# The opening of a second transformer layer, on eight tiles of x times the product of two norm gains, with the token scale applied to the products

### Which function is being tuned?

```python
def first_block(x, ...):
    ...
        x = x + hier_moe(h, w_group[l], b_group[l], w_expert[l], b_expert[l], w_gate_up[l], w_down[l])
    return rmsnorm(x, norm_final)              # x * rsqrt(mean(x*x) + 1e-6) * norm_final

def second_block(x, ...):
        h = rms_norm(x, norm_mix_pre[l])
        m = hybrid_mixer(h, ...)
        x = x + rms_norm(m, norm_mix_post[l])
...
def hybrid_mixer(h, ...):
    z = h @ w_in                               # 1024 x (384 + 256 + 64 + 2048 + 2048)
    c_q, c_kv, k_r, u_glu, gate_logits = jnp.split(z, IN_OFFSETS, axis=-1)
    q = (rms_norm(c_q, q_norm) @ w_uq)...
    c_kv_n = rms_norm(c_kv, kv_norm)
    k_rope = apply_rope(k_r, cos, sin)
    ...                                        # causal attention; convolution over a * sigmoid(b), from u_glu
```

### What was edited?

- `gain34` is the product of the two gains (`norm_final` and `norm_mix_pre_2`). The halves `hpV` are made from x times `gain34`, without the token scale of either norm, tile by tile behind the last additions of the experts.
- The six low-rank tiles and the first two tiles of the convolution's input are products with `hpV`; VectorE multiplies their results by `r34`, the row of the two norms' scales together. The first two tiles' products are dealt in the order high, low weights, low halves.
- The squares of both norms (x, and x times `norm_final`) go to sixteen tiles on ScalarE and are folded on VectorE in halves (four tiles, two, one), instead of one chain of additions and the Gram products; TensorE sums and spreads them inside the fourth and fifth tile.
- The scaled halves `hpN`, which all later products use, are made behind that, and the first norm's x (needed by the residual) behind the third and fourth fill tile.
- The first slab of weights no longer waits for the further expert blocks' slabs, and PE, ACT and DVE read the count ahead of the expert blocks.

The diff, with removed bodies (they stand above) and unchanged lines left out in part:

```diff
@@ -1729,6 +1731,9 @@
...
+                if bb == 1:
+                    nf, g4 = (vec[:, VCOL[n_]:VCOL[n_] + 8] for n_ in ("norm_final", "norm_mix_pre_2"))
+                    e.go.tensor_tensor(gain34, nf, g4, ALU.mult).then_inc(*e.inc(dv, "gain34"))
...
@@ -1745,11 +1750,13 @@
             e.go.dma_start(posi2, bass.AP(tensor=src.tensor, offset=src.offset, ap=[[0, P], [1, 512]])
                            ).then_inc(*e.inc(in_pos, 2, 16))
-        def if_more(e, body, mine):
+        def extra_blocks(e):
             e.wait_ge(*dv("eidi"))
+            return e.go.value_load(eidi[0:1, 16:17], min_val=0, max_val=16)
+        def if_more(e, v, body, mine):
             was, seen = [s.n for s in mine], dict(e.passed)
-            v = e.go.value_load(eidi[0:1, 16:17], min_val=0, max_val=16)
             with e.go.If(v > 0):
                 body(e)
             with e.go.Else():
@@ -1760,38 +1767,76 @@
...
+        n3 = Norm("n3", 8, D, tm[0], None, roots[0], ps[7])
+        n4 = Norm("n4", 8, D, tm[6], None, roots[1], ps[6])
+        hpV = (at("hpv_hi", YO + 8 * KB, [P, 8, 512], F32R), at("hpv_lo", 128 * KB, [P, 8, 512], F32R))
+        squares = (at("sq3", 64 * KB, [P, 8, 512]), at("sq4", 112 * KB, [P, 8, 512]))
+        r34, r3row = tm[5], tm[4]
+        def extra_added(e):
+            e.wait_ge(*dv(("xm", NB - 1, 7)))
         def back_act(e):
+            def square(n, k0, k1):
+                for k in range(k0, k1):
+                    e.go.activation(squares[n][:, k, :], x[:, k, :], ACT.Square, scale=(1.0, vcol("norm_final", k))[n]
+                                    ).then_inc(*e.inc(ev, ("sq34", n, k)))
+            e.wait_ge(*dv("gain34"))
+            e.tile_end = fill_t[15]
+            act_hi(e, qk_t[0])
             for k in range(8):
...
+                e.wait_ge(*dv(("xm", NMAIN - 1, k)))
+                e.go.activation(hpV[0][:, k, :], x[:, k, :], ACT.Copy, scale=gain34[:, k:k + 1]).then_inc(*e.inc(ev, ("hpV", k)))
+            act_hi(e, qk_t[1])
+            square(0, 0, 8)
+            square(1, 0, 3)
+            act_hi(e, qk_t[2])
+            square(1, 3, 8)
+            e.go.activation(col[:, 1:2], eps, ACT.Sqrt).then_inc(*e.inc(own_a))
+            act_hi(e, qk_t[3])
             act_root(e, n3)
...
+            e.wait_ge(*mm(("n4", "sum")))
+            e.go.activation(roots[1], n4.bank[:, 0:NT], ACT.Copy, scale=1.0 / D).then_inc(*e.inc(ev, "mean4"))
+            act_hi(e, qk_t[4])
+            e.wait_ge(*dv("mean4"))
+            e.go.activation(r2, roots[1], ACT.Sqrt, bias=eps).then_inc(*e.inc(ev, "root4"))
+        def back_dve(e):
+            def fold(n, acc):
+                q = squares[n]
+                e.wait_ge(*ev(("sq34", n, 7)))
+                e.go.tensor_tensor(q[:, 0:4, :], q[:, 0:4, :], q[:, 4:8, :], ALU.add).then_inc(*e.inc(own_v))
+                e.wait_ge(*e.last)
+                e.go.tensor_tensor(q[:, 0:2, :], q[:, 0:2, :], q[:, 2:4, :], ALU.add).then_inc(*e.inc(own_v))
+                e.wait_ge(*e.last)
+                e.go.tensor_tensor(acc[:], q[:, 0, :], q[:, 1, :], ALU.add).then_inc(*e.inc(dv, (("n3", "n4")[n], "add", 7)))
+            e.conv = e.inputs = 0
+            e.tile_end = fill_t[15]
+            dve_lo(e, qk_t[0])
             for k in range(8):
...
+                e.wait_ge(*ev(("hpV", k)))
+                e.go.scalar_tensor_tensor(out=hpV[1][:, k, :], in0=x[:, k, :], scalar=gain34[:, k:k + 1],
+                                          in1=hpV[0][:, k, :].bitcast(F32), op0=ALU.mult, op1=ALU.subtract).then_inc(*e.inc(dv, ("hpV", k)))
+            dve_lo(e, qk_t[1])
+            fold(0, n3.acc)
+            dve_lo(e, qk_t[2])
+            fold(1, n4.acc)
+            dve_lo(e, qk_t[3])
+            e.go.memset(ureg[:, :, 0:30], 0.0).then_inc(*e.inc(dv, "pad2"))
             dve_recip(e, n3)
...
+            e.wait_ge(*e.last)
+            e.wait_ge(*ev("mean4"))
+            e.go.tensor_tensor(roots[1], roots[1], roots[0], ALU.mult).then_inc(*e.inc(own_v))
+            e.wait_ge(*e.last)
+            e.go.tensor_tensor(roots[1], roots[1], roots[0], ALU.mult).then_inc(*e.inc(dv, "mean4"))
+            e.wait_ge(*ev("root4"))
+            e.go.reciprocal(r2, r2).then_inc(*e.inc(own_v))
+            e.wait_ge(*e.last)
+            e.go.tensor_tensor(roots[1], r2, roots[0], ALU.mult).then_inc(*e.inc(dv, ("n4", "recip")))
+            dve_lo(e, qk_t[4])
@@ -1835,6 +1880,7 @@
...
+        slabs[K0].before = max(moe_w[h_][0][0] for h_ in range(2 * NMAIN) if GU_SLOT[h_ % RING] == slabs[K0].slot)
...
@@ -1854,40 +1900,83 @@
             e.go.dma_start(cw, a["conv2T"]).then_inc(*e.inc(in_cw, "cw", 16))
         def p2_pe(e):
...
+            def part(g, w, v, k0, k1, arrived):
+                t = qk_t[g]
+                e.wait_ge(*(hi(("hi", t)) if w == 0 else lo(("lo", t))))
+                for k in range(k0, k1):
+                    if arrived is not None:
+                        e.wait_ge(*arrived(k))
+                    i = e.go.matmul(ps[g][:], pair_of(t)[w][:, k, :], hpV[v][:, k, :], start=(w, v, k) == (0, 0, 0),
+                                    stop=(w, v, k) == (0, 1, 7))
+                if (w, v, k1) == (0, 1, 8):
+                    i.then_inc(*e.inc(mm, ("tile", t)))
+            def sums34(k):
+                if k == 4:
+                    pe_sum(e, n3)
+                    pe_sum(e, n4)
+                return dv(("hpV", k))
+            def rows34(k):
+                if k == 1:
+                    pe_spread(e, n4)
+                    pe_spread(e, n3)
+                return dv(("hpV", k))
+            part(0, 0, 0, 0, 8, lambda k: ev(("hpV", k)))
+            part(0, 1, 0, 0, 8, None)
+            part(1, 0, 0, 0, 8, None)
+            part(0, 0, 1, 0, 8, lambda k: dv(("hpV", k)))
+            part(1, 1, 0, 0, 8, None)
+            part(1, 0, 1, 0, 8, None)
+            pe_tile(e, qk_t[2], ps[2][:], hpV)
+            pe_tile(e, qk_t[3], ps[3][:], hpV, sums34)
+            pe_tile(e, qk_t[4], ps[4][:], hpV, rows34)
+            pe_tile(e, qk_t[5], ps[5][0:64, :], hpV)
+            e.wait_ge(*ev("r34"))
             pe_sum(e, n_q)
...
+            e.wait_ge(*dv(("p2", 0)))
+            pe_tile(e, fill_t[0], ps[0][:], hpV)
+            e.wait_ge(*ev("r3row"))
             pe_sum(e, n_kv)
...
             pe_spread(e, n_q)
+            e.wait_ge(*dv(("p2", 1)))
+            pe_tile(e, fill_t[1], ps[1][:], hpV)
             pe_spread(e, n_kv)
...
+            e.wait_ge(*dv(("p2", 5)))
             products(e, ps[4][0:64, :], [(sw64[0:64, 0:64], tm[7][0:64, :])], "swkr")
...
+            for j in range(2, P2_FILL):
+                e.wait_ge(*dv(("p2", j)))
+                pe_tile(e, fill_t[j], ps[j][:], hpN, (lambda k: dv(("hpN", k))) if j == 2 else None)
+        def hpn_u(k):
+            return tm[1 + k % 2]
         def p2_act(e):
...
+            def high(k0, k1):
+                for k in range(k0, k1):
+                    e.wait_ge(*dv(("hpN", "u", k)))
+                    e.go.activation(hpN[0][:, k, :], hpn_u(k)[:], ACT.Copy).then_inc(*e.inc(ev, ("hpN", k)))
+            def square(N, k, g):
+                e.wait_ge(*dv(("p2", g)))
+                act_square(e, N, k, qk_dst[g])
+            e.wait_ge(*mm(("n4", "row")))
+            e.go.activation(r34[:], n4.bank[:], ACT.Copy).then_inc(*e.inc(ev, "r34"))
+            act_hi(e, qk_t[5])
+            e.wait_ge(*mm(("n3", "row")))
+            e.go.activation(r3row[:], n3.bank[:], ACT.Copy).then_inc(*e.inc(ev, "r3row"))
+            for g in range(3):
+                square(n_q, g, g)
+            act_hi(e, fill_t[0])
+            square(n_kv, 0, 3)
+            square(n_kv, 1, 4)
+            high(0, 3)
+            act_hi(e, fill_t[1])
+            act_root(e, n_q)
+            high(3, 8)
+            act_hi(e, fill_t[2])
             act_root(e, n_kv)
             for j in range(P2_FILL):
                 fill_act(e, j)
@@ -1897,12 +1986,17 @@
             if j % 2 == 0:
                 e.wait_ge(*mm(("tile", fill_t[j])))
                 e.wait_ge(*dv(("fill", j - 1)))
+                if j == 0:
+                    e.wait_ge(*dv(("scaled", 0)))
                 e.go.activation(sig_of(j)[:], fill_bank(j)[:], ACT.Tanh, scale=0.5).then_inc(*e.inc(ev, ("fill", j)))
             act_hi(e, fill_t[j] + 2)
         def fill_dve(e, j):
             m = j // 2
+            if j < 2:
+                e.wait_ge(*mm(("tile", fill_t[j])))
+                e.go.tensor_tensor(fill_bank(j)[:], fill_bank(j)[:], r34[:], ALU.mult).then_inc(*e.inc(dv, ("scaled", j)))
             dve_lo(e, fill_t[j] + 2)
             if j % 2:
                 while e.conv < 32 * (m - 1):
@@ -1910,6 +2004,8 @@
                 e.wait_ge(*ev(("fill", j - 1)))
                 e.wait_ge(*mm(("tile", fill_t[j])))
                 e.wait_ge(*dv(("cv", m - 2, 30)))
+                if j == 1:
+                    e.wait_ge(*dv(("scaled", 1)))
```

(94 more changed lines are left out.)

### What did one profiled run look like?

The page is one execution under the profiler, slowest core; times in us unless marked ns, Lnnn a source line. Parts: engine busy times, 40 slices in busy tenths (PEclk is TensorE's granted clock), DMA queues, the critical chain, the costliest instruction groups (busy, mean ns, idle before and its releaser), DMA issues.

```text
span 2789.3 us, 30210 instructions
## 1 busy us (share of the span) xinstructions
PE 2634.7 (94%) x12176; PEld 1984.3 (71%) x12176; DVE 1513.1 (54%) x2825; ACT 1028.9 (37%) x1763; POOL 15.3 (1%) x20
## 2 busy tenths in 40 slices
PE   7989998889997999899999999989899999999998
PEld 6867777634446566678778888767678778778786
DVE  6257756467664589865354444675543233344534
ACT  5344445321113223224333233357743244432222
POOL 0000000000000000000000000000000000000000
PEclk9889999989998999999999999999999999999999
DMA  5411101399964100213212222212123323113120
GB/s 156 90 36 48 31 31 61 124 398 415 425 274 136 48 23 23 91 61 121 91 60 91 92 90 92 76 61 76 61 85 96 91 61 106 61 61 121 61 91 31
DMA packets 179967, 296.03 MB, mean 106 GB/s; under 512 B 26224, under 2 KB 122992, under 8 KB 171632
## 3 DMA queue, kind: packets, MB, share of 16 engines
q1 hardware_dynamic: 176304, 282.52, 29.1%
q0 software_dynamic: 2304, 8.39, 0.7%
q10 hardware_dynamic: 1216, 3.15, 0.3%
HBM read 288.79 MB, written 4.19 MB: 105 GB/s over the span
## 4 chain that ended last, share of the span: by engine, by line
PE 60%; DVE 5%; ACT 4%; issue 1%; DVEq 0%; ACTq 0%
PE ps L317 16%; PE ps L319 16%; PE ps L318 16%; PE ps L325 7%; PE ps L2016 2%; DVE ps L1941 1%; PE ps L331 1%; PE ps L384 1%; PE ps L340 1%; PE ps L2113 1%; PE ps L2043 0%; ACT L2837 0%; ACT L2819 0%; DVE t L355 0%; DVE arena L2601 0%
## 5 line engine op out<-in xcount | busy, mean ns | idle before, releaser
L303 DVE TENSOR_TENSOR ws0l<-w,ws0h 128x1024 fp32r<-128x1024 f32 (+1 forms) x125 | 135.7, 1085 | 133.3 <-ACT ws0h L295 131.6
L303 DVE TENSOR_TENSOR ws1l<-w,ws1h 128x1024 fp32r<-128x1024 f32 (+2 forms) x125 | 134.9, 1079 | 134.5 <-ACT ws1h L295 134.4
L295 ACT ACTIVATE ws1h<-w 128x1024 fp32r<-128x1024 f32 (+2 forms) x125 | 117.3, 938 | 147.9 <-PE ps L319 142.3
L303 DVE TENSOR_TENSOR ws2l<-w,ws2h 128x1024 fp32r<-128x1024 f32 (+1 forms) x93 | 104.6, 1125 | 99.0 <-ACT ws2h L295 99.0
L295 ACT ACTIVATE ws0h<-w 128x1024 fp32r<-128x1024 f32 (+1 forms) x125 | 117.9, 943 | 103.7 <-PE ps L319 103.7
L1941 DVE SCALAR_TENSOR_TENSOR ps<-arena,ps 128x512 f32<-128x512 f32 x224 | 150.9, 747 | 0.0
L325 PE MATMUL ps<-arena 128*128 128x512 f32 (+11 forms) x440 | 136.3, 486 | 1.6 <-ACT t L762 1.1
L340 PE MATMUL ps<-con,t 128*128 128x128 f32 (+1 forms) x556 | 103.9, 285 | 30.3 <-DVE t L2611 7.2
L317 PE MATMUL ps<-hpc_hi,ws2h 128*128 128x512 f32 x312 | 124.2, 398 | 1.5 <-issue 1.5
L340 PEld LDWEIGHTS ps<-con,t 128*128 128x128 f32 (+1 forms) x556 | 69.1, 142 | 77.9 <-issue 22.5
L317 PE MATMUL ps<-hpc_hi,ws1h 128*128 128x512 f32 x304 | 120.9, 398 | 2.1 <-DVE merged L1166 1.1
(11 more groups left out here) (589 smaller groups left out, 6250.8 us busy)
## 6 DMA issues: line engine op xcount, KB each, us to landing
w<-in_w_gate_up SPq DMA_DIRECT2D x32, 2048.0 KB, 16.1
w<-in_w_in SPq DMA_DIRECT2D x39, 1024.0 KB, 5.5
w<-in_w_down SPq DMA_DIRECT2D x32, 1024.0 KB, 13.1
w<-in_w_ff SPq DMA_DIRECT2D x16, 2048.0 KB, 8.3
w<-in_w_in SPq DMA_DIRECT2D x12, 2048.0 KB, 8.4
w<-in_w_in SPq DMA_DIRECT2D x48, 512.0 KB, 5.3
w<-in_w_branch SPq DMA_DIRECT2D x6, 2048.0 KB, 8.0
w<-in_w_out SPq DMA_DIRECT2D x4, 2048.0 KB, 7.9
```

The source lines that it names most:

```text
L295: A_(e).activation(pair_of(t)[0], tiles[t][1], ACT.Copy).then_inc(*e.inc(hi, ("hi", t)))
L303: e.go.tensor_tensor(p[1], tiles[t][1], p[0].bitcast(F32), ALU.subtract).then_inc(*e.inc(lo, ("lo", t)))
```

### How long did it take before?

| | us |
|---|---|
| median of 3 runs | 2792.74 (2783.76 to 2795.12) |
| the profiled execution's own time | 2791.26 |
| its span in the profile | 2789.3 |
| TensorE busy (share of the span) | 2634.7 (94%) |
| VectorE busy | 1513.1 (54%) |
| ScalarE busy | 1028.9 (37%) |
| TensorE's share of the chain that ended last | 60% |

### What was predicted before the run?

A serial chain of two norms and a split was taken to bound the kernel while TensorE waits; 27 us sooner at the sixth tile minus a 3 us wait gives 24 us, so 2769 us, 8 in 10 between 2757 and 2785.

### What happened to the run time?

The kernel now needs 0.76% less time.

| | before | after |
|---|---|---|
| median, us | 2791.83 (11 runs, 2783.76 to 2807.14) | 2767.93 (11 runs, 2764.86 to 2782.45) |
| ratio, 95% interval | | 0.9924 (0.9909 to 0.9939) |
| span of the profiled execution, us | 2789.3 | 2765.1 |
| from the end of the last addition to x to attention's first product, us | 838.69 to 935.77: 97.1 | 837.49 to 911.44: 73.9 |

The kernel got faster: the ratio of all runs gives 0.76% of its time (21 us), with an interval of 0.61 to 0.91% (17 to 25 us), and the medians differ by 23.9 us. In the two profiles the seam between the blocks is 23.1 us shorter; 1.2 us of the difference of the spans (24.2) were there before the last addition, whose end lay anywhere from 836.67 to 842.41 in the profiles of this case.

A forecast was written before the change was run, and what follows sets the result against it.

The forecast's parts named there:

- What bounded the seam: Between the experts' last addition to x and the first low-rank product, two norms and a split stand while TensorE waits.
- The sum to the sixth tile: In the low-rank products, the fourth tile starts at 858 and the sixth ends at 880 against 906.8, 27 us sooner.
- The fold of one norm's squares: On VectorE ahead of the fourth low-rank tile, each of two folds takes an estimated 4.3 us.
- VectorE's queue alone: Ahead of the fourth tile, VectorE's low and weight halves last to about 847, folds and two more weight halves to 858.
- The stretch behind it: From the sixth tile's end to attention's first product, 29 us before: c_q's recip comes late, TensorE waits perhaps 3 us.
- The multiplication for the residual: Behind the low-rank tiles, it should hide behind attention's first products of 4.37 us.
- Reading the count early "should cost nothing": Ahead of the expert blocks, the early read should cost nothing, since the engines wait for gathered tokens there anyway.
- The rival of the clock: TensorE's clock stays at half speed through all ten tiles of small pieces, adding 55 us, 2824 us; slower 0.04.

### Why was the prediction right, and which of its terms were off?

The forecast was 2769 us, 24 us less than before; measured were 2767.93 us and, by the medians, 23.9 us. That the two agree within 0.1 us is chance: the interval of the ratio reaches from 17 to 25 us, and in the seam a gain 0.6 us larger than forecast and a loss 1.5 us larger partly cancel.

**What bounded the seam.** The forecast said that two norms and a split stand between the experts and the first product of the second block's projections while TensorE waits, and that the new opening takes them off the path. This is the main cause, and it was shown by undoing it: with the norms' sums and rows put back in front of the products, and the new halves, squares, folds and early loads kept, the kernel took 2783.94 us, 16 of the 24 us more. The distance from the last addition to x to attention's first product, 97.1 us before and 73.9 after the change, was 89.6 us there.

**The sum to the sixth tile.** Forecast: the fourth low-rank tile starts at 858 us of the span and the sixth ends at 880, 27 us sooner than before; the profile shows 857.26 and 877.85, which is 27.6 us sooner, counted from the last addition to x. The fold of one norm's squares was estimated at 4.3 us, and its three additions end 4.3 us behind the first one's start (2.28, 1.23 and 0.69 us). The path, though, was not VectorE's queue alone, as the forecast had it: it runs through TensorE's first 32 products (9.23 us) and ScalarE's last squares to the second fold. VectorE was idle only 0.53 us in front of that fold, so the two readings give the same time.

**The stretch behind it.** Forecast: from the sixth tile's end to attention's first product 3 us longer, all of it a wait for the reciprocal of c_q's norm; the profile shows 33.6 us (877.85 to 911.44) against 29.1, so 4.5 longer. This is the term that was too small. The wait itself is only 1.2 us; some 0.8 us are no loss, as c_q's sum stood ahead of the sixth tile before; and behind the wait the row of c_q took 2.01 us instead of about 1 and four products 0.4 us each instead of 0.23, with a granted clock of 0.83 between 880 and 890, which the forecast had not counted. The multiplication for the residual did hide, as forecast: it ends at 913.8, and VectorE's next work for attention came at 918.95, released by TensorE.

**The step that was left out.** The forecast's sum took it for granted that the weights were there when the experts' last additions ended. With the first slab's early load undone the kernel took 2780.38 us, 12.4 more, as ScalarE's queue begins with a weight half and stood 14.5 us idle for the load. In the old opening the same early load, with the early count, gave nothing (2791.08 us against 2790.88). The two losses of 12.4 and 16 us overlap and must not be added: without early weights no product can start under the norms.

**Reading the count early "should cost nothing".** It cost nothing, and in the profile it also gained, which the forecast had not seen: with the count read again at the branch the first product came 0.9 us later behind the experts' last one (3.94 against 3.08 us), and attention 2.1 us later. That run's one time was 2766.94 us, no longer than the changed kernel's, so whether any of it reaches the end of the kernel was not settled.

**The rival of the clock.** The forecast's case for slower was a clock that stays at half speed (1.2 GHz) through the small pieces. It did not: between 860 and 880 the granted clock was 1.00 (0.74 before), TensorE being busy for 19.93 of 20 us. Within the seam it was low only behind two waits: 0.50 between 840 and 842, after TensorE had stood idle for 3.1 us behind the experts, and 0.52 between 888 and 890, behind the 1.2 us for c_q. Nor is the clock what gained most. In the old kernel with sixteen products added, whose results nobody reads, the granted clock was 0.97 between 850 and 860 (0.65 before) and 0.83 between 860 and 870 (0.70); the stretch from the first norm's sum to the sixth tile shrank by 3.7 us only (61.2 to 57.5), while the kernel itself got slower, 2794.76 us, because the added products delayed the sum by 8 us. The clock fell back to 0.50 there between 862 and 864; with it full throughout, an estimate from the rate of the products behind 866 is 6.3 us, against 23.1 for the whole seam. Where the norms' sums and rows were put back in front of the products, some 3.7 of the 16 us lost came through the clock too: the sums and rows took 7.5 us at a granted clock of 0.50, against 3.8 at 1.00.

The Trainium skill's page "TensorE: Matmul & The Clock Gate" (Part 1) gives the start-to-start time of products of 512 columns as 426.7 ns at 1.2 GHz and 215.7 ns at 2.4 GHz. The trace agrees within 0.02 us: 0.43 us where the granted clock was 0.52 (888 to 890), and 0.23 us where it was 1.00.

### What carries over to other kernels?

A norm's token scale commutes with the matrix product behind it. Where TensorE waits for a norm, multiply the unscaled input and scale the product; the price is the scaling of every product until a scaled input is made off the path. An opening moved forward needs all its inputs forward: a load that was worth nothing behind the old wait was worth 12 us once the wait had gone, so test the parts both alone and undone from the whole. A higher clock should be bought with useful products: the eleven added ones cost 8 us and won 3.7 (fewer were not tried).

### What did the runs show of the hardware that was not expected?

TensorE stood idle for 3.1 us at a branch that it does not take into the further blocks, with the count read ahead of the blocks and the first operands ready (the first half of x was there at 834.0, the product started at 838.37). The profile names the last half of x (838.35) as what ended this wait, but the product needs only the first: with the early load of the first weights undone it started at 849.29, and the last half ended at 853.44. With the count read at the branch the gap was 3.9 us, and 4.6 us in the old kernel with added products. VectorE passed the same branch within 0.8 us. The Trainium skill's page "Advanced Engine Details and Errata" (Control Flow Timing) gives about 108 ns for a compare-and-branch, a fraction of these gaps. The kernel also waits for its earlier products and raises its semaphores there; what fills the rest was not tried here.
